# Carrying the transpose of a triangular inverse along by its own product, in place of transposing the sum at each level

### What does this kernel compute?

```python
def wkv7_scan(r, decay, k, v, a, b, s0, reverse, return_y):
    # S_t = S_{t-1} (diag(w_t) + a_t b_t^T) + v_t k_t^T ;  y_t = S_t r_t.  S: (B, H, N_value, N_key)
    xs = tuple(jnp.moveaxis(t, 1, 0) for t in (r, decay, k, v, a, b))

    def step(s, inp):
        rt, wt, kt, vt, at, bt = inp
        sa = jnp.einsum('bhvk,bhk->bhv', s, at)
        s = s * wt[:, :, None, :] + sa[..., None] * bt[:, :, None, :] + vt[..., None] * kt[:, :, None, :]
        y = jnp.einsum('bhvk,bhk->bhv', s, rt) if return_y else None
        return s, y

    s_fin, ys = lax.scan(step, s0, xs, reverse=reverse)
    return s_fin, (jnp.moveaxis(ys, 0, 1) if return_y else None)
```

### What does the change do?

The three transposes `tX1` to `tX3` of the sum are replaced by three products `xt1` to `xt3`: the transposed term of the level, with `Z` as the left and `XT` as the right operand, accumulates in PSUM on what `tX0` left in bank 3. They wait for the masked `Z` and for `XT`, no longer for the sum `xa`, and stand at other places of TensorE's order. `T`, in the other half of that bank, no longer clears when `tX0` has been there before it.

```diff
 SCAN_STEP = {
     "pe": (
         ("R1b", 0), ("an", 1), ("ab", 1), ("U0", 0), ("tX0", 1), ("Z1", 1), ("T", 0), ("x1", 1),
-        ("rows", 1), ("U1", 0), ("Z2", 1), ("tX1", 1), ("dS1", 0), ("dS2", 0), ("x2", 1), ("lora", 2),
-        ("Z3", 1), ("tX2", 1), ("y1", 0), ("x3", 1), ("ak", 1), ("tX3", 1), ("Z4", 1), ("y2", 0),
+        ("rows", 1), ("U1", 0), ("xt1", 1), ("Z2", 1), ("dS1", 0), ("dS2", 0), ("x2", 1), ("lora", 2),
+        ("xt2", 1), ("Z3", 1), ("y1", 0), ("x3", 1), ("ak", 1), ("xt3", 1), ("Z4", 1), ("y2", 0),
         ("vnT", 1), ("y3", 0), ("xt4", 1), ("R1a", 1),
...
+            def added_to_turned():
+
+                return product(3, 0, A, A, split(W["Z"], A), whole(W["XT"], A), clear="no", by_direction=True)
+
...
-                    signal(product(3, 1, B, A, whole(W["Nf"], B), split(W["U"], B)), "T", now)
+                    signal(product(3, 1, B, A, whole(W["Nf"], B), split(W["U"], B),
+                                   clear="no" if runs("tX0", near) else "each"), "T", now)
...
+                if runs("xt1", near):
+                    needs(pe, ("Zm1", near), ("XT0", near), ("Te", now))
+                    signal(added_to_turned(), "xt1", near)
                 if runs("Z2", near):
...
-                if runs("tX1", near):
-                    needs(pe, ("xa1", near), ("XT0", near))
-                    signal(turned(3, 0, pairs_of(W["X"])), "tX1", near)
...
+                if runs("xt2", near):
+                    needs(pe, ("Zm2", near), ("XT1", near))
+                    signal(added_to_turned(), "xt2", near)
                 if runs("Z3", near):
...
-                if runs("tX2", near):
-                    needs(pe, ("xa2", near), ("XT1", near))
-                    signal(turned(3, 0, pairs_of(W["X"])), "tX2", near)
...
-                if runs("tX3", near):
-                    needs(pe, ("xa3", near), ("XT2", near))
-                    signal(turned(3, 0, pairs_of(W["X"])), "tX3", near)
+                if runs("xt3", near):
+                    needs(pe, ("Zm3", near), ("XT2", near))
+                    signal(added_to_turned(), "xt3", near)
```

More of the change, by code:

```diff
@@ L2080, in _ @@
                 if runs("XT1", near):
-                    needs(act, ("tX1", near), ("x1", near))
+                    needs(act, ("xt1", near), ("x1", near))
                     signal(act.activation(both("XT"), pair(3, 0), ACT.Copy), "XT1", near)
                 if runs("XT2", near):
-                    needs(act, ("tX2", near), ("x2", near))
+                    needs(act, ("xt2", near), ("x2", near))
                     signal(act.activation(both("XT"), pair(3, 0), ACT.Copy), "XT2", near)
@@ L2094, in _ @@
                 if runs("XT3", near):
-                    needs(act, ("tX3", near), ("x3", near))
+                    needs(act, ("xt3", near), ("x3", near))
                     signal(act.activation(both("XT"), pair(3, 0), ACT.Copy), "XT3", near)
```

### Where does the old version spend its time?

The page is one execution under the profiler, slowest core; times in us unless marked ns, Lnnn a source line. Parts: engine busy times, 40 slices in busy tenths (PEclk is TensorE's granted clock), DMA queues, the critical chain, the costliest instruction groups (busy, mean ns, idle before and its releaser), DMA issues.

```text
span 1532.3 us, 31655 instructions
## 1 busy us (share of the span) xinstructions
PE 1410.5 (92%) x13891; PEld 810.0 (53%) x13891; DVE 759.8 (50%) x1444; ACT 411.1 (27%) x906; POOL 206.6 (13%) x233
## 2 busy tenths in 40 slices
PE   7999999999999999978899998995999989889896
PEld 4546566764645545757788887562333333233332
DVE  5987445555235736756666676663132222122124
ACT  3220054632100015535455544221110010000102
POOL 1200013100001111023333443111000000000001
PEclk9999999999999997979999999986999999999999
DMA  7576331401501111000000000645999999999993
GB/s 290 178 258 222 131 125 18 165 1 42 180 28 55 55 55 56 1 1 4 4 5 4 4 5 11 288 194 211 428 427 428 426 428 427 428 427 427 429 427 145
DMA packets 50874, 284.98 MB, mean 186 GB/s; under 512 B 4136, under 2 KB 7464, under 8 KB 37936
## 3 DMA queue, kind: packets, MB, share of 16 engines
q1 hardware_dynamic: 47312, 270.41, 43.7%
q0 software_dynamic: 2704, 10.18, 1.8%
q10 hardware_dynamic: 720, 2.36, 0.4%
HBM read 276.63 MB, written 6.29 MB: 185 GB/s over the span
## 4 chain that ended last, share of the span: by engine, by line
PE 68%; DMA 11%; issue 9%; DVE 8%; ACT 3%; POOL 1%; SPq 0%; DVEq 0%; ACTq 0%; POOLq 0%
PE PS L1411 11%; PE PS L751 7%; PE PS L1164 7%; DMA arena<-exp_w_up 5%; DMA ring<-exp_w_up 5%; PE PS L1817 4%; PE PS L1758 4%; PE PS L1435 4%; PE PS L616 3%; PE PS L597 3%; PE PS L581 3%; PE PS L1182 2%; PE PS L719 2%; PE PS L713 2%; PE PS L787 2%
## 5 line engine op out<-in xcount | busy, mean ns | idle before, releaser
L1411 PE MATMUL PS<-arena 128*64 128x512 f32 x288 | 131.4, 606 | 11.3 <-DMA arena<-exp_w_up 6.5
L1413 PE MATMUL PS<-arena 128*64 128x512 f32 x288 | 131.5, 607 | 0.0
L799 PE MATMUL PS<-arena,ring 128*128 128x512 f32 (+1 forms) x368 | 127.6, 508 | 0.0
L1411 PE MATMUL PS<-ring,arena 128*64 128x512 f32 x224 | 104.7, 618 | 10.7 <-DMA ring<-exp_w_up 5.7
L751 PE MATMUL PS<-ring,arena 128*128 128x512 f32 (+1 forms) x256 | 109.4, 585 | 1.9 <-ACT arena L1902 1.9
L1413 PE MATMUL PS<-ring,arena 128*64 128x512 f32 x224 | 104.8, 618 | 0.0
L1164 PE MATMUL PS<-arena 64*64 64x64 f32 x3776 | 93.6, 226 | 11.6 <-DVE arena L1519 3.9
L2193 ACT ACTIVATE arena<-PS 64x512 f32<-64x512 f32 x32 | 18.9, 589 | 308.7 <-PE PS L1413 308.7
L799 PEld LDWEIGHTS PS<-arena,ring 128*128 128x128 f32 x368 | 69.4, 189 | 58.1 <-issue 54.3
L2646 DVE TENSOR_TENSOR arena<-PS,arena 64x512 f32<-64x512 f32 x32 | 22.0, 689 | 155.0 <-PE PS L1437 154.8
L2717 DVE TENSOR_TENSOR arena<-arena,PS 64x512 f32<-64x512 f32 x32 | 33.6, 1049 | 125.2 <-ACT arena L2193 125.2
(11 more groups left out here) (396 smaller groups left out, 2655.3 us busy)
## 6 DMA issues: line engine op xcount, KB each, us to landing
arena<-exp_w_down SPq DMA_DIRECT2D x22, 2048.0 KB, 35.0
arena<-exp_w_gate SPq DMA_DIRECT2D x18, 2048.0 KB, 35.3
arena<-exp_w_up SPq DMA_DIRECT2D x18, 2048.0 KB, 39.2
ring<-exp_w_gate SPq DMA_DIRECT2D x14, 2048.0 KB, 35.0
ring<-exp_w_up SPq DMA_DIRECT2D x14, 2048.0 KB, 39.5
ring<-w_ada SPq DMA_DIRECT2D x12, 2048.0 KB, 12.9
ring<-exp_w_down SPq DMA_DIRECT2D x10, 2048.0 KB, 30.8
ring<-w_in SPq DMA_DIRECT2D x9, 2048.0 KB, 8.1
```

The lines of the kernel that those rows point to most:

```text
L799: mm = pe.matmul(bank(b, 0, n), u[:, k, (i % 4) * P:(i % 4) * P + P], hT[:, k, t0:t0 + n], start=(k == 0), stop=(k == KT - 1))
L1411: pe.matmul(bank(c, 0, 512, (0, 64)), x, unit(u)[:, k, c * 512:c * 512 + 512], start=(n == 0 and k == 0), stop=(n == 1 and k == 3))
L1413: mm = pe.matmul(bank(c, 0, 512, (64, 128)), x, unit(u + 1)[:, k, c * 512:c * 512 + 512], start=(n == 0 and k == 0), stop=(n == 1 and k == 3))
```

### How long did it take before?

| | us |
|---|---|
| median of 3 runs (lowest, highest) | 1532.74 (1531.97, 1535.6) |
| the profiled execution: its own time | 1534.1 |
| the profiled execution: its span | 1532.3 |
| TensorE multiplications busy, in the span | 1410.5 |
| VectorE busy | 759.8 |
| ScalarE busy | 411.1 |
| GpSimd busy | 206.6 |

### What did the forecast say?

The prediction took TensorE, with little slack in the recurrence's twelve steps, as the bound. Eight output steps at 0.8 us plus four context steps at 0.5 us add 8.4 us, giving 1541 us, range 1536 to 1547.

### Did it help?

Run time went up by 1.1%.

The changed kernel took 1550.34 us (median of 4 runs, 1546.0 to 1552.98) against 1532.85 us for the kernel before on the same chip (4 runs, 1531.97 to 1535.6). The ratio is 1.0112, with a 95% interval of 1.0093 to 1.0130: it is slower by about 17.5 us, twice what was forecast, and outside the range.

A forecast was written before the change was run, and what follows sets the result against it.

The forecast's parts named there:

- The sign: Whole kernel: the change makes it slower; slower by over 0.3% was given a chance of 0.76.
- the waits it removes: Context step of the recurrence: the third transpose's 0.34 us wait for VectorE's sum goes.
- the term for one exchange: TensorE, recurrence: a two-corner product replacing four transposes costs about 0.88 - 0.59 = 0.29 us, 0.87 us a step.
- 0.8 us for an output step: Roughly eight recurrence steps that write outputs: nearly all added TensorE time is on the path, 0.8 us each.
- 0.5 us for a context step: Four recurrence steps that read the context only: 0.5 us added in each.
- the delay of the masks: VectorE: second new product stands ahead of Z3, so mask and later work start about 0.88 us later, 0.4 us net.
- The strongest rival: Recurrence: products cost 0.55 us, wait and earlier copy save about 0.4 us a step; near 1528 us; faster by over 0.3%: 0.07.

### Why was the prediction wrong?

**The main cause: in the recurrence TensorE gets about 68 instructions in a microsecond, and the change adds 168 to each step.** Three products of 64 instructions stand in place of three groups of transposes of 8. At 68 per microsecond 168 instructions are 2.5 us, and the steps that write outputs grew by 2.16 us, from 21.96 to 24.12. Three runs show that it is the count. The new products work in only two of the array's four corners (quarters of 64x64). With the products laid out over all four corners, which brought each from 0.88 to 0.47 us with the same number of instructions, the kernel took 1553.5 us, no less than the changed kernel's 1550.3. With half the instructions in each product (one head's weights serve two heads, so the result is another) it took 1542.1 us on two corners and 1539.5 on four, where a product takes 0.44 us: on four corners nearly equal array time, and 1.0134 of the time of before with 168 instructions added, 1.0037 with 72.

**The sign was right.** The prediction held that the exchange is a loss because TensorE has no slack in the recurrence, and that the waits it removes are worth little. The time did rise, by 1.12% (0.93 to 1.30%), and nothing that the change removed bought it back. But what ran short was the supply of TensorE's instructions, which the prediction did not count.

**The step that failed is the term for one exchange, 0.88 - 0.59 = 0.29 us.** It priced an exchange of four transposes for a product by the time that the array is held, and put the added instructions at nothing. Both lengths were read rightly. But a product of 64 instructions uses up 64 / 68 = 0.94 us of supply and the four transposes 8 / 68 = 0.12 us; by that the exchange costs 0.82 us and the three of a step 2.5 us. The forecast had 0.8 us for an output step, where 2.16 was measured, and 0.5 us for a context step, where 0.84 was measured. The agreement in sign hid a wrong mechanism. The changed kernel's sum of busy time does not give this away: TensorE is busy 10.4 us longer (1420.9 against 1410.5), just 36 x 0.29. But on four corners it was busy 1410.8 us, as long as before the change, and the kernel was no faster: the array time given back turned into pauses.

**The profile before had the sign of it.** TensorE's waits named "issue" were there in the recurrence, 3.0 us in all, the longest 0.9 us. What the changed kernel has more of is pauses *inside* products: 9.0 us in all, the longest 0.91 us, 5 records before the end of a product, with no semaphore and no operand to wait for. From 790 to 930 us, 15 of TensorE's 27 gaps of over 0.36 us from one matmul's start to the next, 10.3 us in sum, end 1.15 to 1.6 us after a block of instructions has landed; before the change it was 6 gaps with 3.9 us, and with four corners 18 with 14.5 us. Most of them end at the border of a block: in the whole recurrence 21 pauses end at one and the same place of a block of 256 records in the changed kernel, 8 before and 30 with four corners. The 256 instructions up to such a pause's end took 3.74 us on average, in the changed kernel as with four corners, and that is where the 68 per microsecond are a limit. It is not the pace at which TensorE can begin instructions: on four corners the 64 of one product began within 0.47 us. Blocks of 16 KB, some 256 instructions, came every 3.7 to 3.9 us on average in that stretch, in the kernel before as in the slower ones, and in none less than 3.2 us apart. The Trainium skill, page "Runtime: NRT & Kernel Launch", section "Instruction fetch mechanics", says that the sequencer streams instructions in blocks of 16 KiB (256 instructions) through a DMA queue of its own, and that crossing a block costs little and is mostly hidden. The block size agrees with this trace (0.61 MB in 37 blocks); that the fetch is hidden does not hold here, where the pauses reach 0.9 us.

**The new order costs a little, as supposed.** The new products stand ahead of the products `A X` whose results VectorE masks; the prediction put the delay of the masks at about 0.4 us net in a context step. With four transposes in each product's place and the new order kept, the kernel took 1.0019 of the time of before (1.0004 to 1.0034), about 3 us. In its profile the context steps are 0.48 us longer than before (21.30 us) and the output steps 0.10 us (22.06), so the order explains part of the growth of the context steps and hardly any of that of the output steps.

**The strongest rival was wrong as well.** It had the two idle corners overlap with neighbouring products, so that a new product costs 0.55 us, and the time fall to 1528 us. Laid out over four corners the products took 0.47 us, and the kernel took 1553.5 us. The Trainium skill, page "TensorEngine Tiling (Array Packing)", section "Key Properties", says that different tiles work in parallel; the trace agrees (16 small multiplications in 0.47 us on four corners, 0.88 us on two), but this parallel work gained nothing here, where the next instruction had not arrived.

**What stays open.** With half the instructions in the products the loss is 8.4 us on two corners (0.0055 x 1534.53) and 5.7 us on four (0.0037 x 1534.87); the intervals overlap, so how much the corners cost once instructions are fewer isn't settled. Why a block of instructions does not come sooner than after some 3.7 us no run shows. How much of the time before could be had by cutting instructions from the other products was not tried.

### What carries over to other kernels?

Where TensorE does many small multiplications, price an exchange twice: by the time that the array is held, and by the number of instructions; here a float32 multiplication of 64x64 was four of them, a 128x128 transpose two, and about 68 arrived in a microsecond. Idle TensorE time named "issue" that falls inside one product, and ends at the border of a block of 256 instructions, was the sign that the second price was paid. Packing the array better then gained nothing (1553.5 us against 1550.3), and wider operands with half the instructions gained 8 us, though those products computed something else and the kernel stayed slower than before the change.

### What was not expected of the hardware?

TensorE was less busy in the slower kernel: 129.25 of 140 us in the output steps against 133.13. The stream of TensorE's instructions held 66 to 69 per microsecond in six kernels (before, changed and four variants of the new product) whose array time in that window of 140 us differed by 9 us. Most of the pauses inside products end not when a block lands but 1.15 to 1.6 us later, and at the same one of its 256 instructions.
